# Router product with the tokens stationary, and the other experts' row numbers behind the first transposes

### What does this kernel compute?

```python
def moe_swiglu(x, router, w_gate, w_up, w_down):
    B, S, D = x.shape
    xt = x.reshape(B * S, D)
    logits = (xt @ router).astype(jnp.float32)
    top_v, top_i = lax.top_k(logits, TOP_K)
    gates = jax.nn.softmax(top_v, axis=-1)
    combine = jnp.sum(jax.nn.one_hot(top_i, N_EXPERTS, dtype=jnp.float32) * gates[..., None], axis=1)
    y = jnp.zeros((B * S, D), jnp.float32)
    for e in range(N_EXPERTS):
        y = y + combine[:, e:e + 1] * swiglu(xt, w_gate[e], w_up[e], w_down[e]).astype(jnp.float32)
    return y.astype(x.dtype).reshape(B, S, D)
```

### What was edited?

The router product takes the tokens as the stationary operand and the router as the moving one, so that the logits come out with tokens on the partitions; the copy and the two transposes behind it go away. `pick` holds all 8 experts, and their one-hot matrices are made without a wait. TensorE makes the row sums of experts 0 to 3, then the transposes of the first gathered tile, then the sums of experts 4 to 7. VectorE turns the sums of expert 0 into row numbers on their own and those of experts 1 to 7 in one operation, after its part of the first `xg_lo`. The gathers of the two tiles have a semaphore each.

```diff
--- before.py
+++ after.py
@@ -144,6 +144,9 @@
         quad_w = sb("quad_w", [P, 1], where=conv)
         conv.close()
 
+        router_scope = ExitStack()
+        pick = sb("pick", [P, EXPERTS, TT, T], where=router_scope)
+        router_scope.close()
         h_silu = sb("h_silu", [P, TT, BANK])
         h = sb("h", [P, TT, BANK])
         hT_hi = sb("hT_hi", [P, TT, 4, P], f32r)
@@ -153,8 +156,6 @@
         ye = sb("ye", [P, TT, D])
         x_slots = sb("x_slots", [P, TT, D])
         router_x = sb("router_x", [P, KT, T])
-        pick = sb("pick", [P, 2, TT, T])
-        logitsT = sb("logitsT", [EXPERTS, T])
         logits = sb("logits", [P, TT, EXPERTS])
         top_val = sb("top_val", [P, TT, EXPERTS])
         top_idx = sb("top_idx", [P, TT, EXPERTS], u32)
@@ -214,14 +215,13 @@
         crstd_diag, crstd_psum = sem("crstd_diag"), sem("crstd_psum")
         act_out, z_hi, z_lo = sem("act_out"), sem("z_hi"), sem("z_lo")
         x_scaled = sem("x_scaled")
-        logitsT_psum, logitsT_ready = sem("logitsT_psum"), sem("logitsT_ready")
         logits_psum, gate_arg_ready, gate_exp_ready = sem("logits_psum"), sem("gate_arg_ready"), sem("gate_exp_ready")
         chosen_ready, slot_psum, routed = sem("chosen_ready"), sem("slot_psum"), sem("routed")
         rows_zero, moe_zero = sem("rows_zero"), sem("moe_zero")
         rx_act, rx_dve = sem("rx_act"), sem("rx_dve")
         x_rows_out, x_alpha = sem("x_rows_out"), sem("x_alpha")
         pick_ready, row_psum, row_ready = sem("pick_ready"), sem("row_psum"), sem("row_ready")
-        rows_in = sem("rows_in")
+        rows_in = [sem(f"rows_in{st}") for st in range(TT)]
         xg_psum, xg_hi_ready, xg_lo_ready = sem("xg_psum"), sem("xg_hi_ready"), sem("xg_lo_ready")
         xg2_psum, xg2_hi_ready, xg2_lo_ready = sem("xg2_psum"), sem("xg2_hi_ready"), sem("xg2_lo_ready")
         ye_ready, ye_out, ye_free = sem("ye_ready"), sem("ye_out"), sem("ye_free")
@@ -476,9 +476,11 @@
                 if e:
                     pool.wait_ge(panel_used, N_MOE + 1 + (e - 1) * PER_FFN)
                 for st in range(TT):
+                    if e:
+                        pool.wait_ge(rows_in[st], 16 * e)
                     pool.indirect_dma_start(x_slots[:, st, :], None, x_rows[:, :],
                                             bass.IndirectOffsetOnAxis(row_at[:, at, st, 0:1], 0),
-                                            bounds_check=T - 1, oob_is_err=False).then_inc(rows_in, 16)
+                                            bounds_check=T - 1, oob_is_err=False).then_inc(rows_in[st], 16)
 
             def give_back(e):
 
@@ -907,18 +909,16 @@
 
             def one_hot(e):
 
-                if e >= 2:
-                    dve.wait_ge(row_psum, e - 1)
                 for tt in range(TT):
-                    last = nc.vector.tensor_scalar(pick[:, e % 2, tt, :], consts[:, C_IOTA:C_IOTA + T],
+                    last = nc.vector.tensor_scalar(pick[:, e, tt, :], consts[:, C_IOTA:C_IOTA + T],
                                                    slot[:, tt, e:e + 1], None, ALU.is_equal)
                 last.then_inc(pick_ready, 1)
 
-            def row_numbers(e):
-
-                dve.wait_ge(row_psum, e + 1)
-                nc.vector.tensor_scalar(row_at[:, e, :, :].rearrange("p s k -> p (s k)"),
-                                        bank(6 + e % 2, 0, 4), float(NO_ROW), None, ALU.add).then_inc(row_ready, 1)
+            def row_numbers(first, n):
+
+                nc.vector.tensor_scalar(row_at[:, first:first + n, :, :].rearrange("p e s k -> p (e s k)"),
+                                        bank(7 if first == 0 else 6, 0, 4 * n), float(NO_ROW), None,
+                                        ALU.add).then_inc(row_ready, n)
 
             swiglu(N_FFN, None, TT, 0)
             rest_panel(N_PW1)
@@ -1000,8 +1000,6 @@
             rest_panel(N_MOE + 1)
 
 
-            dve.wait_ge(logitsT_psum, 1)
-            nc.vector.tensor_copy(logitsT[:, :], psum[0:EXPERTS, 0, 0:T]).then_inc(logitsT_ready, 1)
             dve.wait_ge(logits_psum, 1)
             step(nc.vector.tensor_copy(logits[:, :, :].rearrange("p t e -> p (t e)"), bank(1, 0, TT * EXPERTS)))
             for tt in range(TT):
@@ -1034,16 +1032,17 @@
                                     ALU.is_gt).then_inc(routed, 1)
             one_hot(0)
             one_hot(1)
-            row_numbers(0)
+            dve.wait_ge(row_psum, 1)
+            row_numbers(0, 1)
             for e in range(2, EXPERTS):
                 one_hot(e)
-                row_numbers(e - 1)
-            row_numbers(EXPERTS - 1)
             dve.wait_ge(gate_exp_ready, 1)
             step(nc.vector.tensor_scalar(gate_arg[:, :], gate_exp[:, :], 1.0, None, ALU.add))
             step(nc.vector.reciprocal(gates[:, :, 0], gate_arg[:, :]))
             step(nc.vector.tensor_tensor(gates[:, :, 1], gates[:, :, 0], gate_exp[:, :], ALU.mult))
             rest_gathered(0)
+            dve.wait_ge(row_psum, EXPERTS)
+            row_numbers(1, EXPERTS - 1)
             dve.wait_ge(routed, 1)
             with dve.Fori(0, EXPERTS) as e:
                 both_tiles = dve.value_load(two_tiles[0:1, bass.ds(e, 1)], min_val=0, max_val=1)
@@ -1250,6 +1249,7 @@
                     last.then_inc(hT_psum, 1)
 
                 if e is not None and nt == 2:
+                    pe.wait_ge(rows_in[1], number_of(16, 16, e))
                     transpose_rows(1, 2)[1].then_inc(xg2_psum, 1)
                 def block(j, e):
 
@@ -1289,7 +1289,7 @@
                             if nt == 1:
                                 transpose_h(j, e)
                             pe.wait_ge(silu_done, q(j, e) + 1)
-                            pe.wait_ge(rows_in, number_of(32 * TT, 16 * TT, e))
+                            pe.wait_ge(rows_in[0], number_of(32, 16, e))
                             for last in transpose_rows(0, 0):
                                 last.then_inc(xg_psum, 1)
                         down(j - 1, 1, e)
@@ -1413,14 +1413,11 @@
             pe.wait_ge(router_in, 16)
             pe.wait_ge(rx_act, 2)
             pe.wait_ge(rx_dve, 2)
-            for kt in range(KT):
-                last = nc.tensor.matmul(psum[0:EXPERTS, 0, 0:T], router[:, kt, :], router_x[:, kt, :],
-                                        start=kt == 0, stop=kt == KT - 1)
-            last.then_inc(logitsT_psum, 1)
-            pe.wait_ge(logitsT_ready, 1)
             for tt in range(TT):
-                last = nc.tensor.transpose(bank(1, tt * EXPERTS, (tt + 1) * EXPERTS), logitsT[:, tt * P:tt * P + P],
-                                           ident[0:EXPERTS, 0:EXPERTS])
+                for kt in range(KT):
+                    last = nc.tensor.matmul(bank(1, tt * EXPERTS, (tt + 1) * EXPERTS),
+                                            router_x[:, kt, tt * P:tt * P + P], router[:, kt, :],
+                                            start=kt == 0, stop=kt == KT - 1)
             last.then_inc(logits_psum, 1)
 
             pe.wait_ge(chosen_ready, 1)
@@ -1435,17 +1432,23 @@
                 at = (slice(None), kt, slice(tt * P, tt * P + P))
                 return xg_hi[at], xg_lo[at]
 
-            for e in range(EXPERTS):
+            def row_sums(e):
+
                 pe.wait_ge(pick_ready, e + 1)
                 for st in range(TT):
                     for tt in range(TT):
-                        at = 2 * st
-                        last = nc.tensor.matmul(bank(6 + e % 2, at, at + 2), pick[:, e % 2, tt, st * P:st * P + P],
+                        at = 2 * st if e == 0 else 4 * (e - 1) + 2 * st
+                        last = nc.tensor.matmul(bank(6 if e else 7, at, at + 2), pick[:, e, tt, st * P:st * P + P],
                                                 row_of[:, tt, e, :], start=tt == 0, stop=tt == 1)
                 last.then_inc(row_psum, 1)
-            pe.wait_ge(rows_in, 16 * TT)
+
+            for e in range(4):
+                row_sums(e)
+            pe.wait_ge(rows_in[0], 16)
             for last in transpose_rows(0, 0):
                 last.then_inc(xg_psum, 1)
+            for e in range(4, EXPERTS):
+                row_sums(e)
             with pe.Fori(0, EXPERTS) as e:
                 both_tiles = pe.value_load(two_tiles[0:1, bass.ds(e, 1)], min_val=0, max_val=1)
                 with pe.If(both_tiles > 0):
```

### What does the profiler show before the change?

The page is one execution under the profiler, slowest core; times in us unless marked ns, Lnnn a source line. Parts: engine busy times, 40 slices in busy tenths (PEclk is TensorE's granted clock), DMA queues, the critical chain, the costliest instruction groups (busy, mean ns, idle before and its releaser), DMA issues.

```text
span 1695.4 us, 20024 instructions
## 1 busy us (share of the span) xinstructions
PE 1577.8 (93%) x7471; PEld 1271.0 (75%) x7472; DVE 1182.8 (70%) x912; ACT 921.5 (54%) x703; POOL 123.4 (7%) x104
## 2 busy tenths in 40 slices
PE   6789999988787999999997999999999999999993
PEld 5567888878565788888885787888887887887882
DVE  4675444467745888444443887888888888888886
ACT  3544343332232776433433776777777777777772
POOL 0103000004002000100000000001001001001000
PEclk9899999998896999999998999999999999999996
DMA  9336555543352999555554899999999999999991
GB/s 293 97 124 193 197 189 183 183 143 137 78 188 77 334 371 349 203 180 173 196 175 164 317 362 354 349 362 351 379 361 346 386 368 341 377 372 352 373 349 75
DMA packets 190534, 440.94 MB, mean 260 GB/s; under 512 B 11797, under 2 KB 15054, under 8 KB 190481
## 3 DMA queue, kind: packets, MB, share of 16 engines
q1 hardware_dynamic: 183552, 429.95, 71.4%
q0 software_dynamic: 6928, 10.24, 1.8%
HBM read 439.76 MB, written 10.49 MB: 266 GB/s over the span
## 4 chain that ended last, share of the span: by engine, by line
PE 87%; DVE 7%; ACT 2%; issue 1%; DMA 1%; SPq 1%; ACTq 0%; POOL 0%; DVEq 0%; POOLq 0%
PE psum L1079 27%; PE psum L1081 27%; PE psum L1080 27%; PE psum L1248 2%; DVE w_lo L708 2%; SPq L352 1%; ACT w_hi L510 1%; PE psum L1443 1%; DMA raw<-in_attn_w_qkv_dram 1%; DVE probs L754 1%; DVE row_max L759 1%; DVE cv L952 1%; PE psum L1319 1%; DVE stats L804 1%; DVE X L818 0%
## 5 line engine op out<-in xcount | busy, mean ns | idle before, releaser
L708 DVE TENSOR_TENSOR w_lo<-raw,w_hi 128x2048 fp32r<-128x2048 f32 x402 | 929.4, 2318 | 338.3 <-ACT w_hi L510 335.0
L510 ACT ACTIVATE w_hi<-raw 128x2048 fp32r<-128x2048 f32 x402 | 769.0, 1915 | 354.8 <-PE psum L1081 340.3
L1079 PE MATMUL psum<-w_hi,xg_hi 128*128 128x512 f32 x1008 | 406.2, 403 | 12.3 <-issue 10.8
L1081 PE MATMUL psum<-w_hi,xg_lo 128*128 128x512 f32 x1008 | 402.2, 399 | 0.0
L1080 PE MATMUL psum<-w_lo,xg_hi 128*128 128x512 f32 x1008 | 399.2, 396 | 1.1 <-issue 1.1
L1079 PE MATMUL psum<-w_hi,hT_hi 128*128 128x512 f32 x616 | 244.8, 397 | 4.8 <-DVE hT_lo L846 4.8
L1081 PE MATMUL psum<-w_hi,hT_lo 128*128 128x512 f32 x616 | 244.3, 397 | 0.0
L1080 PE MATMUL psum<-w_lo,hT_hi 128*128 128x512 f32 x616 | 243.7, 396 | 0.0
L1079 PEld LDWEIGHTS psum<-w_hi,xg_hi 128*128 128x128 f32 x1008 | 191.0, 189 | 60.9 <-issue 14.5
L1080 PEld LDWEIGHTS psum<-w_lo,xg_hi 128*128 128x128 f32 x1008 | 191.0, 190 | 46.7 <-issue 1.8
L1081 PEld LDWEIGHTS psum<-w_hi,xg_lo 128*128 128x128 f32 x1008 | 190.5, 189 | 46.1
(11 more groups left out here) (175 smaller groups left out, 1004.5 us busy)
## 6 DMA issues: line engine op xcount, KB each, us to landing
raw<-in_moe_w_gate_dram SPq DMA_DIRECT2D x114, 1024.0 KB, 5.6
raw<-in_moe_w_up_dram SPq DMA_DIRECT2D x112, 1024.0 KB, 5.6
raw<-in_moe_w_down_dram SPq DMA_DIRECT2D x112, 1024.0 KB, 5.1
raw<-in_ffn_w_gate_dram SPq DMA_DIRECT2D x14, 1024.0 KB, 5.3
raw<-in_ffn_w_up_dram SPq DMA_DIRECT2D x14, 1024.0 KB, 5.0
raw<-in_ffn_w_down_dram SPq DMA_DIRECT2D x14, 1024.0 KB, 4.9
raw<-in_conv_pw_w_dram SPq DMA_DIRECT2D x12, 1024.0 KB, 5.0
raw<-in_attn_w_qkv_dram SPq DMA_DIRECT2D x6, 1024.0 KB, 15.3
```

The source lines that it names most:

```text
L510: nc.scalar.activation(w_hi[:, n0 % SPLIT, :], raw[:, n0 % RAW, :], ACT.Copy).then_inc(hi_ready, 1)
L708: nc.vector.tensor_tensor(w_lo[:, n0 % SPLIT, :], raw[:, n0 % RAW, :], w_hi[:, n0 % SPLIT, :].bitcast(fp32), ALU.subtract).then_inc(lo_rea ...
L1079: nc.tensor.matmul(o, st[0], mv[0], start=start, stop=False)
L1081: return nc.tensor.matmul(o, st[1], mv[0], start=False, stop=stop)
```

### How long did it take before?

| what | value |
|---|---|
| median of three runs | 1698.64 us (1693.61 to 1699.59) |
| the profiled execution, device time | 1697.24 us |
| its span in the profile | 1695.4 us |
| TensorE busy | 1577.8 us, 93% |
| VectorE busy | 1182.8 us, 70% |
| ScalarE busy | 921.5 us, 54% |
| GpSimd busy | 123.4 us, 7% |
| mean DMA rate | 260 GB/s |
| mean granted clock of TensorE | 0.963 |

### What was predicted before the run?

It took some 30 us before the first gate product as bound by TensorE and small VectorE steps taking turns, with nothing else full. Router part +1.6 us less 0.9 hidden gave +0.7 us: 1699 us, range 1693 to 1704.

### What happened to the run time?

About level: a run takes 0.15% less time than it did.

| what | before | after |
|---|---|---|
| median of 20 runs | 1696.05 us (1693.61 to 1699.59) | 1693.95 us (1692.09 to 1695.52) |
| ratio, 95% interval | | 0.9985 (0.9978 to 0.9992) |
| the profiled execution's span | 1695.4 us | 1692.7 us |
| TensorE busy | 1577.8 us | 1577.9 us |
| mean granted clock of TensorE | 0.963 | 0.960 |

A forecast was written before the change was run, and what follows sets the result against it.

The forecast's parts named there:

- all later time is the expert loop, which the diff leaves alone, so only a shift of the first gate product counts: After the routing stretch of some 30 us: the unchanged expert loop adds no term; only the first gate product's shift counts.
- a shift of +0.7 us: At the first gate product: +1.6 us from the router part less 0.9 hidden by the row numbers' new order.
- within 0.5%: Whole kernel: the outcome given 89%, against 6% for faster and 5% for slower by over 0.5%.
- the slot products at half speed: Five slot products in the routing, before at clock 0.97, expected at half speed: 1.1 us more.
- in all 1.6 us lost: Routing: new router product 1.3 us more at low clock, 0.8 returned by copy and transposes, slot products 1.1 more.
- the case for slower: Loop entry laid bare, some 3 us, and low clock 7 us longer in first expert, 3.5 us: 1707 us; 5%.
- the gain of 0.9 us: Between last row sum and first gate product: of 2.58 us, eight transposes take 1.7; the other 0.9 is hidden.
- may eat part: Entering the expert loop, with nothing overlapping it, may take part of the 0.9 us hidden; no size given.
- The way to faster: Row sums run unbroken into the gate products and the clock rises sooner: about 1695 us; faster by over 0.5% 6%.

### Why was the prediction wrong?

**The main cause.** The change costs time in the routing and is faster all the same, because its new router product has 28 more instructions for TensorE, 64 in place of 36, which moves the expert loop in the code. At the old place TensorE's weight loads stood still for 1.85 us at the start of expert 0 and for 2.98 us at the entry of expert 3, and over the 4 us behind the latter the granted clock was 0.53 to 0.61. At the new place neither happens: expert 3 takes 122.26 us instead of 126.20. With nothing but 28 idle instructions added to the kernel before, it took 1691.05 us against 1697.36 (ratio 0.9959, 0.9945 to 0.9973), more than the whole change brings (0.9985, 0.9978 to 0.9992). With 228 idle instructions more in the changed kernel, so that its loop stands 256 later than in the kernel before, both stalls returned, and it took 1704.73 us, of which 3.7 are the idle instructions' own time.

**The step that failed: "all later time is the expert loop, which the diff leaves alone, so only a shift of the first gate product counts".** The loop's products are the same, but its time isn't: -1.72 us in expert 0 and -3.94 in expert 3, against +1.88 in the routing. With +0.99 us ahead of the change and +0.09 elsewhere this is the 2.7 us between the two spans. The forecast was a shift of +0.7 us, and the median fell by 2.1, so the direction came out wrong. That 1693.95 us lay in the range from 1693 us on, and within 0.5%, is luck: the two stalls stood in no term. Of the 5 us between the forecast of 1699 and the measured time, 2.6 are the start from a median of three runs, 1698.64, where 20 runs gave 1696.05.

**The router product: right up to the first row sum, too cheap behind it.** The forecast was 6.9 us for it at the low clock, 0.8 back for the copy and the transposes, 1.1 lost by the slot products at half speed, in all 1.6 us lost. It took 6.96 us, and to the first row sum it was 12.93 us against 11.34, 1.59 lost. The granted clock from 517 to 545 us fell from 0.62 to 0.50: in the old product, which moved 256 columns for each load, it had risen to 1.00 before the end; in the new one it never rose. The sum put the price of that low clock in the first expert at nothing, and only the case for slower named it, as 3.5 us. Measured at the same place of the loop, it is 0.8 us: with the new router product alone first gate product to the end of expert 0 took 127.22 us, and with the old one and 28 idle instructions 126.44. The clock rose 4.9 and 3.2 us after the first gate product in the two. In all, the kernel with the new product alone took 1693.27 us, and the one with 28 idle instructions alone 1691.05.

**The row numbers: right up to the last link, the gain of 0.9 us absent.** Half of the row sums were to run behind the transposes and hide the split of xg. The gather landed in time, and the transposes had no wait. But first row sum to first gate product took 16.66 us against 16.37. Between the last sum and the first gate product now lie 1.27 us of "issue", at the entry of the loop, which before could run while TensorE waited for the split of xg. The prediction said that this entry "may eat part"; it ate all. The part alone gave a ratio of 1.0001 (0.9992 to 1.0010), and with the 28 idle instructions it gave 0.9970 (0.9959 to 0.9981), not better than the 28 alone (0.9959).

**The way to faster that the prediction named** was that the sums run unbroken into the gate products and the clock rises sooner. The clock did rise sooner, 5.1 us after the first gate product instead of 7.1, but the order of the sums isn't why. At the old place first gate product to the end of expert 0 took 128.84 us with the new order of the sums and 128.99 with the old one; with 28 idle instructions it took 126.44 us in both orders, and the clock rose after 3.2. A hint stood in the trace before: expert 3, with one tile, took 126.20 us and each of the next ones 122.27, with a gap at its entry that nothing released.

**What stays open.** That where the loop stands in the code makes the stalls come and go is shown; that they are waits for code is inferred. The packets of the code queue go from 39 to 34 with them, and one starts 0.9 to 1.7 us ahead of each stall, but it ends at most 0.6 us after the stall begins. Why 28 instructions suffice is argued. Counted in the built program, with one weight load for each matmul, the loop is 1,962 instructions of TensorE long. By the page "Runtime: NRT & Kernel Launch" of the Trainium skill, section "Instruction fetch mechanics", TensorE's instruction memory is 128 KiB, 2048 instructions, refilled in blocks of 16 KiB or 256 instructions. By that page the loop is an estimated 1962 / 256 = 7.7 blocks, which touches 8 or 9 of them depending on where it starts, and 8 fit. The packets of 16 KB agree with the page's block. No run looked for the other places at which a stall begins or ends. The largest standstill stays in every kernel: at the entry of expert 2, behind expert 1, the only one with two tiles, the matmuls stand 8.26 us before and 8.58 after, with four code packets from 915 to 929 us in the kernel before. VectorE finished `w_lo` 2.3 us before its end in the kernel before, so weights may hold up a part of it too, and how much of it is code was not tested. The idle instructions gained 6.3 us in the medians, where the two profiles differ by 4.3; the profiled execution of that run, 1692.96 us, was 1.9 us above its median, and why its executions spread from 1688.97 to 1694.44 us isn't known.

### What carries over to other kernels?

An edit ahead of a long loop with branches (here 1,962 instructions of TensorE) can move that loop onto or off a stall, though it changes nothing in it. Compare equal iterations in the trace, and look for "issue" gaps at their entries and for code packets that go on after the first turns. Before you credit a small change with a small gain, add idle instructions to the old kernel until its loop stands where the new one's does, and time that. Here the better kernel is the old routing with 28 idle instructions: its ratio is 0.9959, against 0.9985 for the change.

### What did the runs show of the hardware?

- A stall costs more than its wait. At the entry of expert 3 TensorE's weight loads stood still for 2.98 us and its matmuls for 2.54, the granted clock was then 0.53 to 0.61 over 4 us, and the expert took 3.94 us longer in all. The packet of code just ahead of the stall took 0.9 us.
- Taken branches back to the head of the loop needed no code packet at all in the last five turns (experts 3 to 7) where the loop stood 28 instructions later, while DMA ran at 357 GB/s (1178 to 1660 us of the kernel after); so code stays resident over turns. The Trainium skill, on the page "Runtime: NRT & Kernel Launch", section "Instruction fetch mechanics", says that a taken branch outside "the current 2-page window forces a DMA fetch" and stalls. The stalls at the old place would fit that rule, but the turns without a packet do not fit a window of two blocks: a turn with one tile runs through about 670 of the loop's 1,962 instructions, by the page's block of 256 an estimated 2.6 blocks. The measurement decides: TensorE keeps more than two blocks here.
- An idle instruction that holds two met waits isn't free: 100 of them ahead of the first transposes moved those from 6.29 to 13.53 us, which makes at least 72 ns for each.
- Products that load 128 columns and move 8 kept a granted clock of 0.50 through 6.96 us without a pause, while in the old router product, eight products (16 instructions) that moved 256 columns each, it was 0.50 up to 521 us, 0.67 from 521 to 522 us and 1.00 from then to the end at 523.2 us.
